# A decoder step on one core: level solves and state chain of the recurrent stage half a turn later

## The chip, the cores and the metric

One core of a Trainium2 chip runs the whole step. Its engines work side by side, each in the order of its own program, and meet at semaphores: TensorE (PE, matmuls into the eight banks of PSUM), VectorE (DVE), ScalarE (ACT), GpSimd (POOL), and SyncE (SP), which here only issues DMAs. The metric is the time of one execution in device microseconds, the median of several.

## What is computed

One step of a hybrid decoder layer for 1024 new tokens of one sequence and 8 x 8 tokens of eight running sequences:

```python
xn = rmsnorm(x, norm1_g); proj = xn @ w_in
conv_out = swish(layernorm(depthwise_conv31(glu(proj[:, :2*C_CONV]))))
r, k, v, w, a, g = ...          # token shift and small projections of the rest
for t in tokens:                # per head, state S is 64 x 64
    S = S * w_t + (S @ -kk_t) (kk_t * a_t)^T + v_t k_t^T
    y_t = S @ r_t
rwkv_out = (groupnorm(y) + bonus) * g
h = x + concat(conv_out, rwkv_out) @ w_out
h = h + hier_moe(rmsnorm(h))    # top-1 group, top-2 experts of 32
out = rmsnorm(h)
```

## The kernel before

The step runs in three stages: input projection and convolution (to about 362 us of the profile), the recurrence (362 to 634), then output projection, routing and experts. The change is in the second.

The recurrence is computed in chunks of 64 tokens, two chunks (c = 0, 1) to a tile of 128; there are nine tiles (NT = 9), the last with the 64 sample tokens, and eight heads in four pairs (CT = 4). Inside a chunk the recurrence is a triangular system. For tile j these steps follow one another:

- decay, iclr, key_norms, cumulate on PE, decay_tanh, iclr_tanh, exps, key_scale on ACT, keys and scaled_a_b on DVE, scaled_r_k on POOL: the inputs of the tile, scaled by cumulated decays (e_in, e_neg, e_ex, then bt, kt, AR).
- gram_and_values: products of the scaled rows and the transposed values; DVE masks them to PT (first_level), GB1 (first_gb) and, from the products of kt, GK (masked_k). key_tokens transposes bt and kt.
- The triangular matrix is inverted. Its diagonal 16 x 16 blocks go through DRAM to another layout: SP writes u_blocks (line 604) and reads them back (608, u_in); DVE inverts them (small_blocks, whole_blocks, lines 2645 to 2669); ACT makes a transposed copy (blocks_turned, 1075); SP writes x_blocks (613) and reads them back (618, inv_in). The function invert_blocks does this for j = 0, 1, ... strictly in order, so the u_blocks of tile j go out behind the reads of x_blocks of tile j - 1. Two doubling levels on PE (k = 4 and 5) then build the 64 x 64 inverse XF from the blocks; each level is a product, a mask on DVE (level_masks), a product, and copies on ACT (x_copies).
- The chain of states, chunk by chunk: rhs from keys and state (rhs_keys, rhs_state, rhs_copy), the solve (solve_u, u_copy), the new state (state_u on PE, new_state on DVE), and y from keys, state and u (y_keys, y_state, y_u, y_copy).
- Group norm of y (gn_centre, gn_square, gn_variance, gn_root, gn_inverse, y_scaled, to_channels, gn_affine), bonus (r_times_k on POOL, bonus, bonus_v), gate and gated.

The four compute engines have each a function turn(j), j = 1 to 7, and one for the first and the last turn. Turn j works on four tiles at once: inputs of tile j + 1, products and blocks of tile j, levels and whole chain of tile i = j - 1, and group norm and gate of tiles j - 2 and j - 3. The order inside a turn is written out by hand. On PE (lines 1960 to 2027): grams and values of j; decay and iclr; level 4 of i with the first rhs and the key products of j; key_tokens; level 5; key_norms; the first solve; to_channels; the first state; bonus; the second rhs; cumulate of j + 1; the second solve; gate; the second state. On DVE new_state(i, 0) stands between small_blocks and whole_blocks, and scaled_a_b behind whole_blocks; on ACT blocks_turned(j) stands behind exps, key_scale and the second u_copy.

Of the kernel before, what the change touches and what calls it, by code (L numbers as in the profile page):

```python
# [10 lines left out]
ALU = mybir.AluOpType  # L11
# [3 lines left out]
P = 128  # L15
# [56 lines left out]
def hybrid_decoder_step(nc, x_prompt, x_sample, state_conv, state_shift, state_wkv, norm1_g, w_in, conv_w, conv_b,  # L72
# [5 lines left out]
    with ctx:  # L78
# [25 lines left out]
        headmean = sb("headmean", [P, P])  # L104
# [77 lines left out]
        conv_rstd = [at(O_XR + 5 * D - SEQ, SEQ), at(O_HX + 10 * C, NS)]  # L182
# [18 lines left out]
        stat_gn = take(2 * NS)[:, NS:]  # L201
        gsum, gvar = stat_gn[:, 0:8], stat_gn[:, 8:16]
# [60 lines left out]
        blk_tmp = MM.rearrange("p c h n -> p (c h n)")[:, 0:C // 2]  # L263
# [165 lines left out]
        def decay_bank(j):  # L429
            return 6 if j else 7  # L430
# [24 lines left out]
        inv8_psum = sem("inv8_psum")  # L455

# [323 lines left out]
        def _(pool):  # L780
# [47 lines left out]
            for m, v in ((headsum, 1.0), (headmean, 1.0 / HD)):  # L828
                link(pool.memset(m[:, :], 0.0))
                link(pool.memset(m[0:64, 0:64], v))  # L830
                link(pool.memset(m[64:128, 64:128], v))
# [10 lines left out]
            def scaled_r_k(j):  # L842
# [7 lines left out]
                if r == P:  # L850
                    pool.tensor_copy(e_last[j % 3], e_in.rearrange("p h (c n) -> p h c n", c=2)[:, :, :, 63])
# [158 lines left out]
        def _(act):  # L1010
# [287 lines left out]
            def turn(j):  # L1298
                i = j - 1
# [16 lines left out]
                rhs_copy(2 * i + 1)  # L1316
                y_copy(i, 0, 2)
                exps(j + 1)
                key_scale(j + 1)
                u_copy(2 * i + 1)  # L1320
                blocks_turned(j)
                if j >= 2:
                    gn_square(j - 2)
                y_copy(i, 1, 3)

            def last_turn_of_prompt():
                j, i = NT - 1, NT - 2
                gn_root(j - 3)
                tok_copy(j, 0, vtok, 0)
# [158 lines left out]
        def _(pe):  # L1488
# [299 lines left out]
            def rhs_keys(i, c, hp):  # L1788
                return product(hp, chain(i, c, B_RHS), GK[i % 2][:, c, :, 0, :], vtok[i % 2][:, c, :, :], last=False,
# [6 lines left out]
            def state_keys(i, c, hp):  # L1796
                return product(hp, chain(i, c, B_S), ktok[i % 2][:, c, :, :], vtok[i % 2][:, c, :, :], last=False,
# [8 lines left out]
            def y_keys(i, c, hp):  # L1806
                return product(hp, banks(2 + c)[:, 0:256], GK[i % 2][:, c, :, 1, :], vtok[i % 2][:, c, :, :], last=False,
# [1347 lines left out]
```

## Time and profile before

| what | us |
|---|---|
| median of 3 runs | 1180.27 (1179.73 to 1181.55) |
| the profiled execution | 1184.61 |
| its span, first to last instruction | 1182.8 |
| TensorE busy in the span | 1074.6 (91%) |
| DVE, ScalarE, POOL busy | 665.6, 356.4, 213.6 |
| mean granted TensorE clock | 0.959 of 2.4 GHz |

The times in the rows are microseconds from the span's start. A timeline gives start, length, engine, line of the kernel, operation and shapes; in brackets stands how long the engine was idle before and what ended that. The chain of waits is followed back from the last instruction, at each step to what released it. SPq is SyncE's queue: its lengths are those of issuing, not of the transfers.

### The profile page before, as it was taken

To read this page: it belongs to the slowest core of one execution; us is meant where nothing else is said; L and a number is where in the kernel's file an instruction comes from. 1 tells how busy PE (TensorE), PEld (TensorE's weight loads), DVE (VectorE), ACT (ScalarE), POOL (GpSimd) and SP (SyncE) were. 2 spreads that over 40 slices of the span, in tenths; PEclk is the share of its full clock that TensorE was granted. 3 is DMA by queue.
4 is the path that set the end of the run, shared out by engine and by line. 5 is a ranking of instruction groups with operands and counts; after the bars stand their busy time and mean duration, and the time that the engine had idled before them with its cause. 6 is when DMAs were issued, how large, how long until landed. Compare 5 with 4: busy or idle time off the path is not lost.

```text
span 1182.8 us, 24194 instructions
## 1 busy us (share of the span) xinstructions
PE 1074.6 (91%) x9392; PEld 636.7 (54%) x9393; DVE 665.6 (56%) x1136; ACT 356.4 (30%) x691; POOL 213.6 (18%) x278
## 2 busy tenths in 40 slices
PE   7999999999997767777689999985999999999986
PEld 5666666666665766766685455554333333333342
DVE  6388999973668666666543321456434343343416
ACT  6000011101335555555432221113132323222324
POOL 4000000000011312222220011001333333242110
PEclk9999999999998888898999999986999999999999
DMA  9211111100000111111124322138898889999839
GB/s 277 65 35 36 36 36 44 33 27 22 1 1 8 23 21 19 18 19 20 20 48 188 106 63 71 45 120 339 326 377 317 323 311 342 414 406 404 329 115 389
DMA packets 97790, 171.44 MB, mean 145 GB/s; under 512 B 44490, under 2 KB 69249, under 8 KB 88419
## 3 DMA queue, kind: packets, MB, share of 16 engines
q1 hardware_dynamic: 90211, 152.31, 36.2%
q0 software_dynamic: 7488, 17.84, 4.3%
q8 instruction: 66, 1.08, 0.4%
q14 instruction: 25, 0.20, 0.1%
HBM read 153.64 MB, written 25.91 MB: 152 GB/s over the span
## 4 chain that ended last, share of the span: by engine, by line
PE 79%; DMA 8%; DVE 4%; SPq 3%; ACT 3%; issue 2%; POOLq 0%; DVEq 0%; ACTq 0%
PE ps L1688 27%; PE ps L2306 13%; PE ps L2156 9%; PE ps L2336 7%; PE ps L1704 7%; SPq L618 2%; DMA arena<-y_rows 2%; PE ps L2293 2%; DMA arena<-in_w_exp_up_dram 2%; DMA x_blocks<-arena 2%; PE ps L2186 1%; DMA arena<-x_blocks 1%; PE ps L1730 1%; DMA arena<-in_w_exp_down_dram 1%; ACT arena L1065 1%
## 5 line engine op out<-in xcount | busy, mean ns | idle before, releaser
L1688 PE MATMUL ps<-arena 128*128 128x384 f32 (+1 forms) x1032 | 316.6, 468 | 0.0
L1688 PEld LDWEIGHTS ps<-arena 128*128 128x128 f32 x1032 | 195.3, 190 | 118.0 <-issue 1.9
L2306 PE MATMUL ps<-arena 128*64 x416 | 188.5, 596 | 3.0 <-DVE arena L3040 1.4
L2309 PE MATMUL ps<-arena 128*64 128x512 f32 x416 | 188.5, 596 | 0.0
L2458 DVE SCALAR_TENSOR_TENSOR arena<-arena,cw 128x1024 f32<-128x1024 f32 x240 | 168.2, 777 | 0.4
L1704 PE MATMUL ps<-arena 64*64 64x64 f32 x2960 | 101.9, 240 | 57.6 <-DMA arena<-x_blocks 35.9
L1704 PEld LDWEIGHTS ps<-arena 64*64 64x64 f32 x2960 | 92.9, 153 | 63.8 <-issue 44.1
L2306 PEld LDWEIGHTS ps<-arena 128*64 128x64 f32 x416 | 54.4, 136 | 111.8 <-issue 111.6
L2156 PE MATMUL ps<-arena 128*128 128x512 f32 x256 | 113.1, 596 | 0.0
L2336 PE MATMUL ps<-arena 128*64 x208 | 96.5, 607 | 2.4 <-ACT arena L1443 2.4
L2339 PE MATMUL ps<-arena 128*64 128x512 f32 x208 | 96.5, 607 | 0.0
L2156 PEld LDWEIGHTS ps<-arena 128*128 128x128 f32 x256 | 47.5, 190 | 57.1 <-issue 57.0
L964 POOL DMA_INDIRECT late<-xn_rows,g_idx x24 | 65.9, 2744 | 20.4 <-POOL g_idx L961 20.4
L870 POOL COPY lastz<-arena 128x1 f32<-128x1 f32 x14 | 11.4, 813 | 318.0 <-ACT arena L1161 318.0
L1155 ACT ACTIVATE arena<-ps 128x768 f32<-128x768 f32 x14 | 11.4, 812 | 178.6 <-PE ps L1688 178.6
L3061 DVE COPY arena<-arena 128x4096 f32 x26 | 59.4, 2283 | 8.5 <-SPq L707 6.7
L3046 DVE TENSOR_TENSOR small<-ps,small 128x256 f32<-128x256 f32 x26 | 11.0, 424 | 89.6 <-ACT small L1427 89.6
L2336 PEld LDWEIGHTS ps<-arena 128*64 128x64 f32 x208 | 26.8, 138 | 53.0 <-issue 53.0
L3070 DVE COPY arena<-ps 128x256 f32<-128x256 f32 x26 | 11.0, 424 | 78.1 <-PE ps L2322 78.1
L1443 ACT ACTIVATE arena<-arena 128x2048 f32 x26 | 49.6, 1908 | 17.5 <-SPq L711 16.3
L2309 PEld LDWEIGHTS ps<-arena 128*64 128x64 f32 x416 | 54.4, 136 | 0.0
L1730 PE MATMUL ps<-arena 64*64 64x128 f32 x544 | 41.6, 313 | 6.9 <-DVE arena L2492 6.9
(370 smaller groups left out, 1490.3 us busy)
## 6 DMA issues: line engine op xcount, KB each, us to landing
arena<-in_w_exp_gate_dram SPq DMA_DIRECT2D x32, 1024.0 KB
arena<-in_w_exp_up_dram SPq DMA_DIRECT2D x32, 1024.0 KB
arena<-in_w_exp_down_dram SPq DMA_DIRECT2D x32, 1024.0 KB, 9.4
arena<-in_w_in_dram SPq DMA_DIRECT2D x22, 512.0 KB, 4.1
arena<-in_x_prompt_dram SPq DMA_DIRECT2D x16, 512.0 KB, 8.2
arena<-y_rows SPq DMA_DIRECT2D x8, 1024.0 KB, 16.3
arena<-in_w_out_dram SPq DMA_DIRECT2D x2, 2048.0 KB
xn_rows<-arena SPq DMA_DIRECT2D x8, 512.0 KB, 2.9
```

The source lines that it names most:

```text
L964: pool.indirect_dma_start(out=xg[b], out_offset=None, in_=xn2_rows, in_offset=bass.IndirectOffsetOnAxis(ap=g_idx[b][:, :], axis=0), bounds ...
L1443: act.activation(wd.rearrange("p c n -> p (c n)"), wring[:, bass.ds(slot, 1), 2 * DC * F:].rearrange("p a n -> p (a n)"), ACT.Copy)\
L1688: ins = pe.matmul(banks(proj_bank(q) + piece)[:, 0:n1 - n0], win[q % 6][:, c, :], xnT[:, c, n0:n1], start=(c == 0), stop=(c == DC - 1))
L1704: ins = pe.matmul(dst[h, hp * 64:hp * 64 + 64], lhs[k, hp, :], rhs[k, hp, :], start=alone or (first and hp == 0), stop=alone or last, skip ...
L1730: ins = pe.matmul(banks(2 + c)[half(p), hp * P:(hp + 1) * P], lhs[h, hp, t], AR[j % 3][h, hp, :, t], start=True, stop=True)
L2156: ins = pe.matmul(banks(2 * (i % 2) + half)[0:r, :], lhs, wout[c // CT][:, c % CT, half * 512:half * 512 + 512], start=(c == 0), stop=(c = ...
L2306: pe.matmul(banks(b)[0:HS, :], xgT[b][:, c, 0:HS], wring_gu[:, bass.ds(slot, 1), 0:2, c, :].rearrange("p a w f -> p (a w) f"), start=(c == ...
L2309: ins = pe.matmul(banks(b)[HS:P, :], xgT[b][:, c, HS:P], wgu[b][:, :, c, :], start=(c == 0), stop=(c == DC - 1))
L2336: pe.matmul(banks(5 + half)[0:HS, :], hT[:, c, 0:HS], wring[:, bass.ds(slot, 1), n0:n0 + 512].rearrange("p a n -> p (a n)"), start=(c == 0 ...
L2339: ins = pe.matmul(banks(5 + half)[HS:P, :], hT[:, c, HS:P], wd[:, c, half * 512:half * 512 + 512], start=(c == 0), stop=(c == 1))
L2458: dve.scalar_tensor_tensor(out=dst, in0=src, scalar=w, in1=dst, op0=ALU.mult, op1=ALU.add).then_inc(conv_tap, 1)
L3061: dve.tensor_copy(wgu[b].rearrange("p w c f -> p (w c f)"), wring[:, bass.ds(slot, 1), 0:2 * DC * F].rearrange("p a n -> p (a n)"))\
```

## The change

It moves work between the halves of a turn and between turns; what is computed stays. The levels of tile i = j - 1 stay in turn j, now in its second half. The chain of a tile is cut after its first rhs: the solves, the second rhs, both states and y of tile m = j - 2 stand in the first half of turn j, between grams, decay and iclr, bonus, to_channels and gate. cumulate(j + 1) becomes PE's last step of a turn. On DVE scaled_a_b comes ahead of whole_blocks, both at the end, and the two new_state are in the first half; on ACT blocks_turned(j - 1) follows the copy of the values of tile j; on POOL y_scaled follows r_times_k. For this vtok and GB1 get a third buffer, e_last a fourth, blk_tmp a place of its own (a constant that nothing reads goes), and the waits follow. The last turn begins with the same first half.

```diff
-stat_gn = take(2 * NS)[:, NS:]
-gsum, gvar = stat_gn[:, 0:8], stat_gn[:, 8:16]
+blk_tmp = take(2 * P)
+gsum, gvar = take(8), take(8)
 ...
-e_last = [take(CT, 2) for _ in range(3)]
+e_last = [take(CT, 2) for _ in range(4)]
 rn = take(NT, 8)
 ktok = [gain[:, c * C:(c + 1) * C].rearrange("p (c h n) -> p c h n", c=2, h=CT) for c in range(2)]
-GB1.append(at(O_EX + N, 2, CT, 64))
+off[0] = O_XR + 5 * D - SEQ
+vtok.append(take(2, CT, 64))
+GB1.append(take(2, CT, 64))
+GB8 = at(O_EX + N, 2, CT, 64)
 ...
+def value_rows(i):
+    return vtok[i % 3] if i < NT - 1 else vtok[0]
 ...
     for j in range(NT):
-        if j >= 3:
-            y_scaled(j - 3)
         if 1 <= j < NT - 1:
             r_times_k(j - 1)
         if j >= 3:
+            y_scaled(j - 3)
             y_plus_bonus(j - 3)
 ...
+    def first_half(j):
+        m = j - 2
+        if j >= 2:
+            u_copy(2 * m)
         if j >= 3:
             gn_root(j - 3)
         if j == 3:
             conv_root(2)
-        norms_wide(j + 1)
-        tok_copy(j, 0, vtok, 0)
-        iclr_tanh(j + 1)
+        if j < NT - 1:
+            norms_wide(j + 1)
+            tok_copy(j, 0, value_rows(j), 0)
+        if j >= 2:
+            blocks_turned(j - 1)
+        if j < NT - 1:
+            iclr_tanh(j + 1)
+        if j >= 2:
+            rhs_copy(2 * m + 1)
+        if j < NT - 1:
+            decay_tanh(j + 1)
+        if j >= 2:
+            y_copy(m, 0, 2)
+            u_copy(2 * m + 1)
+            if 3 <= j < NT - 1:
+                gn_affine(j - 3, 4)
+            y_copy(m, 1, 3)
+
+    def turn(j):
+        i = j - 1
+        first_half(j)
         rhs_copy(2 * i)
         x_copies(i, 4)
-        decay_tanh(j + 1)
-        tok_copy(j, 1, btok, tok_bank(j))
-        tok_copy(j, 2, ktok, 0)
+        tok_copy(j, 1, btok[j % 2], tok_bank(j))
+        tok_copy(j, 2, ktok[j % 2], 0)
         x_copies(i, 5)
-        u_copy(2 * i)
-        if j >= 3:
-            gn_affine(j - 3, 4)
-        rhs_copy(2 * i + 1)
-        y_copy(i, 0, 2)
         exps(j + 1)
         key_scale(j + 1)
-        u_copy(2 * i + 1)
-        blocks_turned(j)
         if j >= 2:
             gn_square(j - 2)
-        y_copy(i, 1, 3)
 
     def last_turn_of_prompt():
         j, i = NT - 1, NT - 2
-        gn_root(j - 3)
-        tok_copy(j, 0, vtok, 0)
+        first_half(j)
+        tok_copy(j, 0, value_rows(j), 0)
         powers_copy(0)
         rhs_copy(2 * i)
 ...
     def gram_and_values(j):
         for c in range(2):
-            if j >= 2:
-                pe.wait_ge(y_done, 2 * j - 3 + c)
 ...
     def second_state(i):
-        for hp in range(CT):
-            y_state(i, 1, hp)
         pe.wait_ge(u_done, 2 * i + 2)
         for hp in range(CT):
             ins = state_u(i, 1, hp)
         ins.then_inc(s_psum, 1)
+        for hp in range(CT):
+            y_state(i, 1, hp)
         for hp in range(CT):
             ins = y_u(i, 1, hp)
         ins.then_inc(y_psum, 1)
 ...
+    def chain_u(m):
+        n = 2 * m
+        pe.wait_ge(rhs_done, n + 1)
+        pe.wait_ge(x_done, level_count(m, 5, 1))
+        pe.wait_ge(tok_done, 3 * m + 5)
+        for hp in range(CT):
+            ins = solve_u(m, 0, hp)
+        ins.then_inc(u_psum, 1)
+
+    def chain_state(m):
+        n = 2 * m
+        pe.wait_ge(u_done, n + 1)
+        for hp in range(CT):
+            rhs_keys(m, 1, hp)
+            ins = state_u(m, 0, hp)
+        ins.then_inc(s_psum, 1)
+
+    def chain_rhs(m):
+        n = 2 * m
+        pe.wait_ge(gb_done, m + 3)
+        pe.wait_ge(s_done, n + 2)
+        for hp in range(CT):
+            y_keys(m, 0, hp)
+            ins = rhs_state(m, 1, hp)
+        ins.then_inc(rhs_psum, 1)
+        pe.wait_ge(rhs_psum, n + 2)
+        for hp in range(CT):
+            y_state(m, 0, hp)
+            y_keys(m, 1, hp)
+        for hp in range(CT):
+            ins = y_u(m, 0, hp)
+        ins.then_inc(y_psum, 1)
+
+    def first_half(j):
+        m = j - 2
+        if j >= 2:
+            chain_u(m)
+        scaled_ready(j)
+        if j < NT - 1:
+            gram_and_values(j)
+        else:
+            gram(j, bt, gb_psum)
+        if j >= 2:
+            chain_state(m)
+        if j < NT - 1:
+            if j == 1:
+                pe.wait_ge(cvar_done, len(PIECES))
+            if j >= 4:
+                pe.wait_ge(aff_done, j - 3)
+            decay(j + 1, decay_bank(j + 1))
+            pe.wait_ge(kk_done, 2 * j + 1)
+            iclr(j + 1)
+        if j >= 2:
+            chain_rhs(m)
+            second_u(m)
+        if j < NT - 1:
+            if j >= 3:
+                pe.wait_ge(decay_sum, j + 2)
+                to_channels(j - 3, 4)
+            bonus(j - 1)
+        if j >= 2:
+            second_state(m)
+        if 3 <= j < NT - 1:
+            pe.wait_ge(tok_done, 3 * j + 1)
+            gate(j - 3, 0)
+
     def turn(j):
         i = j - 1
         n = 2 * i
-        scaled_ready(j)
-        gram_and_values(j)
-        pe.wait_ge(kk_done, 2 * j + 1)
-        pe.wait_ge(s_sum, n)
-        decay(j + 1, decay_bank(j + 1))
-        iclr(j + 1)
-        if j == 1:
-            pe.wait_ge(cvar_done, len(PIECES))
-        if j >= 2:
-            pe.wait_ge(rk_used, j - 1)
-        if j >= 4:
-            pe.wait_ge(mix_done, j - 3)
+        first_half(j)
+        pe.wait_ge(iclr_done, j + 2)
+        key_norms(j + 1)
+        pe.wait_ge(decay_sum, j + 2)
+        pe.wait_ge(rk_used, j)
+        if j >= 3:
+            pe.wait_ge(aff_done, j - 2)
         free_for_rhs(i, 0)
         for c in range(2):
             x = level_in(i, 4, c)
 ...
         pe.wait_ge(gb_done, j + 1)
         for c in range(2):
             pe.wait_ge(mm_done, level_count(i, 4, c))
-            m, xt = MM[:, c, :, :], XX[:, 1, c, :, :]
+            if j >= 2:
+                pe.wait_ge(y_done, 2 * j - 3 + c)
+            mk, xt = MM[:, c, :, :], XX[:, 1, c, :, :]
             for hp in range(CT):
-                product(hp, banks(4 + c)[:, 0:256], xt, m, alone=True)
+                product(hp, banks(4 + c)[:, 0:256], xt, mk, alone=True)
                 key_gram = gram_of(hp, j, c, kt, other)
-                ins = product(hp, banks(4 + c)[:, 256:512], m, xt, alone=True)
+                ins = product(hp, banks(4 + c)[:, 256:512], mk, xt, alone=True)
             ins.then_inc(xx_psum, 1)
         key_gram.then_inc(gk_psum, 1)
-        pe.wait_ge(decay_sum, j + 2)
         pe.wait_ge(tok_done, 3 * j + 1)
+        if j >= 3:
+            pe.wait_ge(mix_done, j - 2)
         key_tokens(j)
         pe.wait_ge(rhs_done, n + 1)
         for c in range(2):
 ...
                     state_keys(i, 0, hp)
                 ins = product(hp, banks(4 + c)[:, 0:256], PT[i % 2][:, c, :, :], x, alone=True)
             ins.then_inc(yl_psum, 1)
-        pe.wait_ge(iclr_done, j + 2)
-        key_norms(j + 1)
         level_x(i, 5)
-        pe.wait_ge(tok_done, 3 * j + 2)
-        first_u(i)
-        if j >= 3:
-            to_channels(j - 3, 4)
-        else:
-            bonus(i)
-        first_state(i)
-        if j >= 3:
-            bonus(i)
-        second_rhs(i)
+        pe.wait_ge(tok_done, 3 * j + 3)
         cumulate(j + 1)
-        second_u(i)
-        if j >= 3:
-            gate(j - 3, 4)
-        second_state(i)
 
     def last_turn_of_prompt():
         j, i = NT - 1, NT - 2
-        scaled_ready(j)
-        gram(j, bt, gb_psum)
+        first_half(j)
+        pe.wait_ge(mix_done, j - 3)
 ...
     def whole_blocks(j):
-        if j:
-            dve.wait_ge(xx_psum, level_count(j - 1, 5, 1))
 ...
     def turn(j):
         first_level(j, mask_ar)
+        if j >= 2:
+            new_state(j - 2, 0)
         first_gb(j, mask_ar)
-        level_masks(j - 1, 4)
+        if j >= 3:
+            gn_inverse(j - 3)
         decay_add(j + 1)
         if j >= 2:
-            gn_centre(j - 2)
+            new_state(j - 2, 1)
+        bonus_v(j - 1)
+        level_masks(j - 1, 4)
+        keys(j + 1)
         if j >= 3:
-            gn_inverse(j - 3)
+            gated(j - 3, 0)
         masked_k(j, mask_ar)
         level_masks(j - 1, 5)
-        keys(j + 1)
+        if j >= 2:
+            gn_centre(j - 2)
         small_blocks(j)
-        new_state(j - 1, 0)
+        scaled_a_b(j + 1)
         whole_blocks(j)
-        bonus_v(j - 1)
-        scaled_a_b(j + 1)
-        new_state(j - 1, 1)
-        if j >= 3:
-            gated(j - 3, 4)
         if j >= 2:
             gn_variance(j - 2)
```

In the full diff PE's waits on y_done stand, in gram, only before the products of kt; first_gb(j) waits for y of tile j - 3 in place of j - 2; the copies of btok and ktok wait as before; decay uses banks 7, 6 and then 4; and the last turn on DVE has new_state of tile 6 ahead of level_masks, like the others.

## Rows read from the trace of the kernel before

**Rows 1.** The page, part 4: shares of the chain of work that ended last.

```profile
PE 79%; DMA 8%; DVE 4%; SPq 3%; ACT 3%; issue 2%; POOLq 0%; DVEq 0%; ACTq 0%
```

**Rows 2.** The chain in order of time (start, length, what), in the recurrent stage.

```profile
418.58 2.73 PE ps L1704 x62
445.92 2.73 PE ps L1704 x62
...
504.47 2.73 PE ps L1704 x62
...
520.86 1.11 PE ps L1659 x16
...
591.34 1.97 PE ps L1704 x32
```

**Rows 3.** Waits, 362 to 634 us: who waited for whom, total, times, longest.

```profile
PE ps L1704 <- DMA arena<-x_blocks: 35.9, 8, 6.5
```

**Rows 4.** Windows: busy time and instructions of each engine, granted clock, DMA share, GB/s.

```profile
499.70:504.40 4.70, 0.00 (x0) 0.00 (x0) 1.06 (x2) 3.62 (x8) 0.00 (x0) 1.00 0.33 31
504.40:507.90 3.50, 3.43 (x90) 3.46 (x94) 1.82 (x4) 0.38 (x1) 0.00 (x0) 0.51 0.17 19
```

**Rows 5.** Timeline of SyncE's queue (start, length in us), turns 3 and 5.

```profile
444.23 3.73 SPq L604 DMA_DIRECT2D u_blocks<-arena  x8
449.07 1.28 SPq L608 DMA_DIRECT2D arena<-u_blocks  x2
...
499.07 3.75 SPq L618 DMA_DIRECT2D arena<-x_blocks  x8
502.92 3.71 SPq L604 DMA_DIRECT2D u_blocks<-arena  x8
509.01 1.15 SPq L608 DMA_DIRECT2D arena<-u_blocks  x2
525.91 1.28 SPq L613 DMA_DIRECT2D x_blocks<-arena  x2
528.77 3.75 SPq L618 DMA_DIRECT2D arena<-x_blocks  x8
```

**Rows 6.** Timeline of TensorE, turn 5, the first piece of key_norms and part of level 5.

```profile
511.30 0.66 PE L1582 MATMUL ps<-ident,arena 128*128 128x128 f32 x4
...
513.03 0.79 PE L1704 MATMUL ps<-small,arena 64*64 64x64 f32 x18 [0.47 <-issue]
```

**Rows 7.** Timeline of DVE, turn 4's end and turn 5.

```profile
498.89 0.67 DVE L2692 TENSOR_REDUCE arena<-arena 128x8 f32<-128x512 f32 x1
...
513.83 0.17 DVE L2650 TENSOR_TENSOR arena<-arena 128x12 f32<-128x12 f32 x1
...
517.83 1.64 DVE L2663 TENSOR_TENSOR arena<-arena 128x256 f32<-128x256 f32 x1
...
519.96 0.59 DVE L2663 TENSOR_TENSOR arena<-arena 128x256 f32<-128x256 f32 x1
...
521.01 0.41 DVE L2669 TENSOR_REDUCE arena<-arena 64x32 f32<-64x256 f32 x1
...
523.18 1.31 DVE L2487 SCALAR_TENSOR_TENSOR arena<-arena 128x512 f32<-128x512 f32 x1 [1.04 <-issue]
```

**Rows 8.** Timeline of POOL, turn 5.

```profile
510.03 1.29 POOL L885 TENSOR_TENSOR arena<-arena 128x512 f32<-128x512 f32 x1
517.76 1.27 POOL L898 TENSOR_TENSOR arena<-arena 128x512 f32<-128x512 f32 x1 [6.43 <-ACT arena L1258]
522.68 1.27 POOL L848 TENSOR_TENSOR arena<-arena 128x512 f32<-128x512 f32 x1 [3.65 <-ACT arena L1132]
```

**Rows 9.** Timeline of ScalarE, turns 4 and 5.

```profile
499.60 0.30 ACT L1249 ACTIVATE arena<-arena,stat 128x8 f32<-128x8 f32 x1 [1.01 <-DVE arena L2692]
...
500.32 0.58 ACT L1210 ACTIVATE arena<-ps 128x512 f32<-128x512 f32 x1
...
525.25 0.63 ACT L1077 ACTIVATE arena<-arena 64x256 f32<-64x256 f32 x1
```

More of the change, by code:

```diff
@@ L103, in hybrid_decoder_step @@
         headsum = sb("headsum", [P, P])
-        headmean = sb("headmean", [P, P])
+        sample_std = sb("sample_std", [P, NS])
         head_sel = sb("head_sel", [P, CT, 8])
@@ L429, in decay_bank @@
         def decay_bank(j):
-            return 6 if j else 7
+            return (7, 6, 4)[min(j, 2)]
         def key_bank(j):
@@ L827, in _ @@
             select(seqmask[:, :, :], ALU.is_ge, ST - 1, 0, [[ST, SB], [-1, 64]])
[L828 to L831, printed above, removed]
+            link(pool.memset(headsum[:, :], 0.0))
+            link(pool.memset(headsum[0:64, 0:64], 1.0))
+            link(pool.memset(headsum[64:128, 64:128], 1.0))
             link(pool.memset(head_sel[:, :, :], 0.0))
@@ L1206, in tok_copy @@
                 act.wait_ge(tok_psum, 3 * j + m + 1)
-                if j >= 2:
+                if j >= 2 and (m or j == NT - 1):
                     act.wait_ge(y_psum, 2 * (j - 1))
+                elif j >= 3:
+                    act.wait_ge(y_psum, 2 * (j - 2))
                 nc_ = chunks_of(j)
-                act.activation(dst[j % 2][:, 0:nc_, :, :], banks(b)[:, 0:nc_ * CT * 64].rearrange(
+                act.activation(dst[:, 0:nc_, :, :], banks(b)[:, 0:nc_ * CT * 64].rearrange(
                     "p (c h n) -> p c h n", c=nc_, h=CT), ACT.Copy).then_inc(tok_done, 1)
@@ L1738, in gram @@
                 for c in range(chunks_of(j)):
-                    if j >= 2:
+                    if done is gk_psum and j >= 2:
                         pe.wait_ge(y_done, 2 * j - 3 + c)
@@ L1788, in rhs_keys @@
             def rhs_keys(i, c, hp):
-                return product(hp, chain(i, c, B_RHS), GK[i % 2][:, c, :, 0, :], vtok[i % 2][:, c, :, :], last=False,
+                return product(hp, chain(i, c, B_RHS), GK[i % 2][:, c, :, 0, :], value_rows(i)[:, c, :, :], last=False,
                                half=other)
@@ L1796, in state_keys @@
             def state_keys(i, c, hp):
-                return product(hp, chain(i, c, B_S), ktok[i % 2][:, c, :, :], vtok[i % 2][:, c, :, :], last=False,
+                return product(hp, chain(i, c, B_S), ktok[i % 2][:, c, :, :], value_rows(i)[:, c, :, :], last=False,
                                half=other)
@@ L1806, in y_keys @@
             def y_keys(i, c, hp):
-                return product(hp, banks(2 + c)[:, 0:256], GK[i % 2][:, c, :, 1, :], vtok[i % 2][:, c, :, :], last=False,
+                return product(hp, banks(2 + c)[:, 0:256], GK[i % 2][:, c, :, 1, :], value_rows(i)[:, c, :, :], last=False,
                                half=other)
@@ L1815, in y_u @@
             def y_u(i, c, hp):
-                return product(hp, banks(2 + c)[:, 0:256], GB1[i % 2][:, c, :, :], UU, first=False)
+                return product(hp, banks(2 + c)[:, 0:256], GB1[i % 3][:, c, :, :], UU, first=False)
             def free_for_rhs(i, c):
@@ L2115, in _ @@
             pe.wait_ge(u_done, n8 + 1)
-            heads(banks(4)[:, 0:256], GB1[2][:, 0, :, :], UU, first=False).then_inc(y_psum, 1)
+            heads(banks(4)[:, 0:256], GB8[:, 0, :, :], UU, first=False).then_inc(y_psum, 1)
             def new_states(hp):
@@ L2619, in first_gb @@
                 gb = ps[:, 2:2 + nc_, :].rearrange("p c (h e n) -> p c h e n", h=CT, e=2)
-                if j >= 2:
-                    dve.wait_ge(y_psum, 2 * (j - 1))
-                dve.tensor_tensor(GB1[j % 2 if j < NT - 1 else 2][:, 0:nc_], gb[:, :, :, 1, :], over(mask[:, 1, :], nc_), ALU.mult)\
+                if 3 <= j < NT - 1:
+                    dve.wait_ge(y_psum, 2 * (j - 2))
+                dve.tensor_tensor((GB1[j % 3] if j < NT - 1 else GB8)[:, 0:nc_], gb[:, :, :, 1, :], over(mask[:, 1, :], nc_), ALU.mult)\
                     .then_inc(gb_done, 1)
@@ L2768, in _ @@
             dve.tensor_tensor(inv_p, inv_u, eye2.unsqueeze(1).broadcast_to([P, CT, 64]), ALU.add).then_inc(pt_done, 1)
+            new_state(i8 - 2, 0)
+            first_gb(i8, mask_ar8)
+            gn_inverse(i8 - 3)
+            new_state(i8 - 2, 1)
             level_masks(i8 - 1, 4)
-            first_gb(i8, mask_ar8)
             gn_centre(i8 - 2)
-            gn_inverse(i8 - 3)
             masked_k(i8, mask_ar8)
```

23 lines of the change are left out of this document (9 added, 14 removed).

## The prediction, made before the change was run

> **What bounds the kernel now.** I read the profile from the outside in. The chain that ended last is TensorE for 79% of the span [rows 1], so the question is which stretch of it holds something else. In the recurrent stage (turns 1 to 8, 392 to 616 us) the chain of waits in order of time shows one thing recurring: TensorE's first product of the level solve of a turn, which I call X. It starts at 418.58, 445.92, 504.47 and 591.34 us in turns 2, 3, 5 and 8 [rows 2]. An early turn lasts 445.92 - 418.58 = 27.3 us, a late one 29.7 (the queue's read for X goes out at 499.07 and again at 528.77 [rows 5]), and the five from turn 3 to turn 8 take 591.34 - 445.92 = 145.4. The waits say what X waits for: the read of x_blocks, the inverted 16x16 blocks on their way back from DRAM, 35.9 us in eight waits [rows 3]. In 499.7 to 504.4 TensorE did nothing, DVE 1.06 us of work, and in the 3.5 us after it TensorE ran at a granted clock of 0.51, that is at 1.2 GHz [rows 4]. So each turn pays twice for that round trip: about 4.7 us of silence, and 3.5 us at half speed, worth up to 1.7 us.
>
> The queue's timeline gives the round trip. The two writes are issued at 525.91 and the reads at 528.77, as the write must land first: 2.9 us. From the first of eight read issues to X it is 504.47 - 499.07 = 5.4 us. Behind the reads the same queue starts the next tile's u_blocks write at 502.92, 3.85 us after the first read issue, and its read at 509.01, 6.1 us later (in turn 3 it was 449.07 - 444.23 = 4.8) [rows 5]. The x_blocks write waits for ScalarE's transposed copy of the blocks, 525.25 to 525.88 [rows 9]. DVE had finished the blocks at 521.42 [rows 7], so ScalarE's copy came 3.8 us later, held by exps, key_scale and u_copy, which stand ahead of it in that engine's order. What closes the loop is the rest: X, 16.4 us of products to cumulate at 520.86 [rows 2], then exps, key scale, turned copy, 8.3 us of DMA, X.
>
> **The change part by part.** No instruction of weight is added or removed; the work is dealt out anew. (a) The chain of a tile (second rhs, two solves, two states, y) leaves the path between level 5 and cumulate and goes to the first half of the next turn, between X's departure and arrival. (b) On ScalarE blocks_turned goes from behind key_scale to behind tok_copy of the values in the next turn, and whole_blocks goes behind scaled_a_b on DVE. (c) Three buffers are deepened and blk_tmp gets room of its own: this lifts the y_psum and xx_psum waits and costs nothing in time. (d) On POOL r_times_k comes ahead of y_scaled, so it now follows the two big products of scaled_r_k directly. (e) key_norms, gate and to_channels go to the first half; gated(j - 3) then has to be done before key_tokens, as both use bank 0.
>
> I put zero at the end of cumulate (before: 520.86 + 1.11 = 521.97 [rows 2]) and follow the two loops that can set a turn.
>
> The DMA loop runs through SyncE's queue, which works off x_blocks of the old tile, then u_blocks of the new. small_blocks is twelve linked instructions of 0.17 to 0.18 us that start 0.21 apart, 2.5 us [rows 7]. scaled_a_b, now ahead of whole_blocks, is 1.3 (two at 0.7; the 1.31 in the row at 523.18 holds a stall). whole_blocks took 521.42 - 517.83 = 3.6, with its small copy 3.8. In it one product took 1.64 where its twin took 0.59 [rows 7]: it began at 517.83, just after POOL's product of 517.76 to 519.03 [rows 8]; the scaled product at 523.18 stood likewise behind POOL's of 522.68 to 523.95. So DVE lost 1.05 us for one POOL product met. In the new order whole_blocks lies at about 3 to 8 us, and POOL does three products of 1.3 us in a row there (key products from 3.2, when key_scale ends, then r_times_k, 1.29 by the row at 510.03 [rows 8]). It has three instructions that can be held: no stall gives 2.75, three give 5.9; I take two, 4.9, since the first two POOL products certainly overlap. After it come the variance, 0.67 [rows 7], gn_root, norms_wide and tok_copy, 500.90 - 499.60 = 1.3, and blocks_turned, 0.63 [rows 9]: 2.65 with the waits between. Then 2.9 + 3.85 + 6.1 for the queue and the landing of the u_blocks read. For that the trace gives only bounds: more than its issue, 1.15, and less than 513.83 - 509.01 = 4.8, as small_blocks began right behind other DVE work [rows 5, 7]; I take 3.0, the middle. Sum: 2.5 + 1.3 + 4.9 + 2.65 + 2.9 + 3.85 + 6.1 + 3.0 = 27.2 us; with all terms low 22, all high 30.
>
> The rule of the Trainium skill that speaks against (b) and (d) is in SBUF — State Buffer, Who interferes with whom: DVE and GpSimd share a port pair under an exclusive lock, and a DVE instruction with two SBUF inputs waits out a whole GpSimd instruction that was there first, while a reduce never does. Those rows agree. Taken alone, the rule would allow three stalls, 28.2 in place of 27.2.
>
> The TensorE loop: scaled_a_b can start 523.18 - 521.97 = 1.2 us after zero [rows 2, 7]. From there 1.3 + 4.9 + 2.65 + 2.9 + 5.4 = 17.15, so X arrives at 18.35. From X to the end of level 5 it was 513.82 - 504.47 = 9.35 [rows 2, 6]; of this 1.7 goes if the clock is at 2.4 GHz by then, 0.65 for key_norms (511.30, now earlier [rows 6]), and 0.4 comes back for the wait for gated: 7.4. Nothing but cumulate, 1.1, follows. The turn is 18.35 + 8.5 = 26.85.
>
> Does the moved chain fit under the DMA? A group of four pairs of 64-wide products is 0.43 us on TensorE without its tail (the row at 513.03 is such a group with tail and hole, 0.79 [rows 6]); a 128-wide one like bonus or gate is 1.1, as cumulate [rows 2]. chain_rhs waits for first_gb, which is queued on DVE behind whole_blocks, variance, first_level, the first new state and itself, four steps of 0.65 to 0.9 as the one at 498.89 [rows 7]: 1.2 + 1.3 + 4.9 + 2.85 = 10.3 us after zero. TensorE, done with gram and decay at about 6, idles 4 us there. From 10.3 on I count chain_rhs 1.3, a wait of about 1.2 for ScalarE (blocks_turned, a table load and iclr_tanh stand ahead of rhs_copy), second_u 0.45, to_channels 0.9, bonus 1.1, second_state 1.3, gate 1.1 and key_norms 0.65: 8.0, so 18.3, right when X arrives. It fits with nothing to spare. An idle stretch of 4.7 us was followed by 3.5 us at 1.2 GHz [rows 4]; one of 4 us I take to do the same. Those 3.5 us then hit the chain, which makes it about 0.9 us late (the rest is hidden in the wait for ScalarE). So 27.75, and this loop binds, a little above the DMA loop's 27.2. I take 27.8 for a steady turn.
>
> What the new wait holds up: behind chain_rhs in TensorE's queue stand the whole rest of the chain and the levels, and DVE's new_state(m, 1), which level 4's rhs needs, waits for them. While TensorE waits, rhs_copy, y_copy and u_copy wait on ScalarE, all in the shade of the DMA as long as the sum above holds.
>
> **The early and the last turn.** Turn 1 has no chain to move out and turn 2 no group norm. The loop of the DMA starts with the first tiles too, and its 27.2 is what an early turn lasts already, 27.3 [rows 2]. So I give the first three X no gain, and no loss. From X of turn 3 to that of turn 8: four turns of 27.8 and one of 26.8 (the last tile has 64 tokens, its products are half as long) are 138.0 against 145.4: -7.4. In the last turn the 3.5 us at half clock after 591.34 should go, as the chain of tile 6 keeps TensorE busy before it: -1.0 of the possible 1.7; its own chain stays where it was. That makes -8.4; I give 0.6 back for the holes in TensorE's stream that no wait explains, as the 0.47 at 513.03 [rows 6]. Together -7.8 us.
>
> This is the difference of one profiled execution, 1182.8 us of span and 1184.61 in all, 4.3 us above the median of 1180.27; the stage is no part of that difference that I can see, so I take it off the median: 1172.5 us.
>
> **The rivals.** (1) POOL's products are met once only, or the clock doesn't fall in the first half. Then a turn is 26.2: 131 - 1 = 130 against 145.4, and 1165. For it: the twin at 519.96 took 0.59 with no product of POOL beside it [rows 7, 8], and a DVE instruction that is there first may as well hold POOL up. (2) The DMA loop binds: three stalls and a landing of 4.0 give 29.2, the old length; the gain turns into a queue wait and 1180 remains, less the 1 us of the last turn. For it: SyncE's queue is strictly serial, and turns with u_blocks writes over 6 us are the rule. (3) Slower: TensorE's clock. It decides from the point at which a turn is longer than 29.1, the mean of the five. If the granted clock, once fallen in the 4 us wait for first_gb, stays at 1.2 GHz over the whole chain (6.8 us of products, not 3.5), the chain is 2.7 us late and the levels start cold too, 0.8 more: 26.85 + 2.7 + 0.8 = 30.35. The early turns, 27.3 now, would lose 1.5 each. Five times 30.35 is 152, with that +9: 1189. Against it: the 3.5 us at half clock were all there were in that turn, after unbroken products [rows 4]; for it: the chain is not unbroken. On this, in TensorE: Matmul & The Clock Gate, What's actually happening, the Trainium skill says that the gate goes to half rate after idleness and back after sustained work; by it a chain with holes could stay slow, which is this rival.
>
> **How the numbers follow.** Forecast (a turn of 27.1 to 28.6; 1168 to 1177.5): 0.52. Rival 1: 0.15. Rival 2: 0.18. Rival 3 and the like: 0.15. A measurement of this kernel can tell about 0.2%, 2.4 us, from no change. Faster 0.67, same 0.18, slower 0.15. The range of eight in ten leaves out the outer part of rivals 1 and 3: 1164 to 1183.
>
> **What would show it.** After: X starts 27 to 28.5 us apart in turns 4 to 7, and TensorE's wait for x_blocks is under 1 us in place of 4.7. A granted clock of 0.5 stands about 11 us after cumulate, in the chain, and 1.0 at X. In whole_blocks two of three SBUF instructions show over 1 us. blocks_turned stands some 10.5 us after cumulate, held by whole_blocks and gn_root. small_blocks starts within 1 us of the landing of u_blocks. I am wrong if X still waits over 3 us for x_blocks (the DMA loop binds), or if the clock is at 0.5 at X as well.

## The result: slower, and the profile after

The changed kernel takes 1190.52 us, the median of four runs (1189.83 to 1192.58); the old one, beside it, 1180.91. The ratio is 1.0084 (95% interval 1.0066 to 1.0102): 10 us slower, where I had 1172.5 and a range to 1183. The profiled execution has a span of 1188.4 us, 5.6 more than before, at the same mean clock, 0.959; the difference is smaller there because the old kernel's profiled execution was about 4 us above its median.

The page of the kernel after, part 4, the answer to [rows 1]:

```profile
PE 75%; DVE 9%; DMA 6%; SPq 5%; issue 3%; ACT 2%; DVEq 0%; POOLq 0%; ACTq 0%
```

TensorE gave up 4 points of the chain that ends last and DVE took 5. The chain in order of time (start, length, what) answers to [rows 2]; X is now at L1720:

```profile
419.71 1.63 PE ps L1720 x64
...
448.80 1.63 PE ps L1720 x64
...
478.14 1.63 PE ps L1720 x64
...
511.69 1.19 PE ps L1720 x48
...
601.82 1.15 PE ps L1720 x32
```

From X of turn 3 to that of turn 8 it was 145.4 us and is 601.82 - 448.80 = 153.0, where 138.0 was predicted. The waits of the same stretch as in [rows 3] (who waits for whom, total us, times, longest):

```profile
PE ps L1746 <- DVE arena L2555: 33.2, 8, 6.1
...
PEld ps L1720 <- DVE arena L2685: 14.2, 7, 4.2
...
PE ps L1720 <- DMA arena<-x_blocks: 7.5, 7, 1.8
```

The wait for x_blocks, 35.9 us before, is down to 7.5 in seven. In its place TensorE's grams (L1746) wait 33.2 us for DVE's second scaled_a_b product (L2555), and the chain waits for first_gb (L2685). The wait has moved to DVE. DVE at the start of turn 5, the answer to [rows 7]:

```profile
486.55 0.42 DVE L2699 TENSOR_TENSOR arena<-ps,mask_lv 128x256 f32<-128x256 f32 x1 [2.05 <-PE ps L1720]
486.89 0.68 DVE L2745 TENSOR_REDUCE arena<-arena 128x8 f32<-128x512 f32 x1
487.60 0.69 DVE L2746 SCALAR_TENSOR_TENSOR arena<-arena 128x512 f32<-128x512 f32 x1
488.21 0.16 DVE L2713 TENSOR_TENSOR arena<-arena 128x12 f32<-128x12 f32 x1
...
489.70 1.13 DVE L2715 TENSOR_TENSOR arena<-arena 128x24 f32<-128x24 f32 x1
...
491.71 0.69 DVE L2550 SCALAR_TENSOR_TENSOR arena<-arena 128x512 f32<-128x512 f32 x1
492.32 1.75 DVE L2555 SCALAR_TENSOR_TENSOR arena<-arena 128x512 f32<-128x512 f32 x1
494.10 1.14 DVE L2722 COPY arena<-arena 64x32 f32<-64x32 f32 x1
495.27 1.59 DVE L2724 TENSOR_TENSOR arena<-arena 128x256 f32<-128x256 f32 x1
496.90 0.42 DVE L2728 TENSOR_REDUCE arena<-arena 128x32 f32<-128x256 f32 x1
497.35 0.59 DVE L2724 TENSOR_TENSOR arena<-arena 128x256 f32<-128x256 f32 x1
...
498.40 0.41 DVE L2730 TENSOR_REDUCE arena<-arena 64x32 f32<-64x256 f32 x1
```

And POOL beside it, the answer to [rows 8]:

```profile
489.52 1.27 POOL L852 TENSOR_TENSOR arena<-arena 128x512 f32<-128x512 f32 x1 [13.09 <-ACT arena L1135]
...
492.02 1.50 POOL L857 TENSOR_TENSOR arena<-arena 128x512 f32<-128x512 f32 x1 [1.09 <-ACT arena L1068]
493.60 1.60 POOL L864 TENSOR_TENSOR arena<-arena 128x512 f32<-128x512 f32 x1
495.16 1.26 POOL L889 TENSOR_TENSOR arena<-arena 128x512 f32<-128x512 f32 x1
```

Four POOL products, four held DVE instructions: the one of small_blocks at 489.70 took 1.13 where its like takes 0.18, the product of kt 1.75 against 0.69, the small copy 1.14 against 0.18, the first product of whole_blocks 1.59 against its twin's 0.59. That is 0.95 + 1.06 + 0.96 + 1.00 = 4.0 us in one unbroken DVE sequence, and each ends 0.04 to 0.55 us after a POOL product does (those end at 490.79, 493.52, 495.20 and 496.42). DVE's queue runs without a gap from 486.55 on. The two turns behind this one have four such stalls of 1 us each as well. In turns 2 to 4 three instructions are held, some for 0.5 us only: 2.0 us in all in turns 2 and 4, 2.4 in turn 3. The Trainium skill, SBUF — State Buffer, Who interferes with whom, says that the port pair shared by DVE and GpSimd is an exclusive lock, and that issue order decides who blocks: here that shows from both sides, as POOL's products also took 1.50 and 1.60 in place of 1.27.

The queue, the answer to [rows 5] (lengths are those of issuing):

```profile
501.42 1.28 SPq L618 DMA_DIRECT2D x_blocks<-arena  x2
504.29 3.99 SPq L623 DMA_DIRECT2D arena<-x_blocks  x8
508.38 4.79 SPq L609 DMA_DIRECT2D u_blocks<-arena  x8
514.29 1.55 SPq L613 DMA_DIRECT2D arena<-u_blocks  x2
...
535.80 4.79 SPq L623 DMA_DIRECT2D arena<-x_blocks  x8
```

X came 7.4 us after the first read issue (511.69 - 504.29) where it was 5.4, and in the next turn 6.35. For the clock, windows of turn 5 (busy us and instructions of PE, PEld, DVE, ACT, POOL; granted clock, DMA share, GB/s), the answer to [rows 4]:

```profile
494.10:498.70 4.60, 4.58 (x98) 4.46 (x98) 4.45 (x6) 0.00 (x0) 2.32 (x2) 0.50 0.02 4
501.58:504.40 2.82, 2.07 (x93) 1.80 (x97) 0.62 (x2) 2.81 (x7) 1.04 (x1) 1.00 0.19 52
504.40:511.60 7.20, 5.56 (x132) 5.06 (x124) 2.00 (x3) 3.31 (x9) 1.27 (x1) 1.00 0.24 24
511.70:520.40 8.70, 7.90 (x324) 7.46 (x326) 6.96 (x17) 3.58 (x10) 0.00 (x0) 1.00 0.11 25
```

Half rate lies in the grams and the first state products, behind the wait for scaled_a_b, and is over before chain_rhs, which starts at 501.58; at X the clock is full.

What DVE's sequence waits for changes in the course of the stage. At the start of turns 5 and 6 the chain that ended last comes to it from TensorE: small_blocks stands behind the masks of level 5 (486.55, which waited for the product at L1720) and gn_centre, and cumulate, which ends at 488.80, is no part of it. At the start of turns 7 and 8 it comes over SyncE's queue and the read of u_blocks; in turn 7 (start, length, what):

```profile
543.97 2.90 DMA u_blocks<-arena
546.89 0.50 SPq L613
547.44 3.00 DMA arena<-u_blocks
550.47 0.18 DVE arena L2713
```

Both ways run through the same DVE sequence with its stalls.

### The profile page after: what moved, and what is told of

It is laid out like the page before. It is cut to its first block, busy times and chain, and to the rows that moved or that the text cites. A ratio compares the mean times of both kernels' runs of the same rounds, so it can differ in the third digit from the quotient of the medians.

```text
span 1188.4 us, 24204 instructions
## 1 busy us (share of the span) xinstructions
PE 1078.1 (91%) x9392; PEld 638.2 (54%) x9393; DVE 675.9 (57%) x1136; ACT 355.7 (30%) x691; POOL 214.9 (18%) x275
## 4 chain that ended last, share of the span: by engine, by line
PE 75%; DVE 9%; DMA 6%; SPq 5%; issue 3%; ACT 2%; DVEq 0%; POOLq 0%; ACTq 0%
PE ps L1704 26%; PE ps L2369 15%; PE ps L2219 9%; PE ps L2399 8%; PE ps L1720 3%; SPq L623 2%; PE ps L2356 2%; PE ps L2434 2%; DVE arena L2724 1%; PE ps L2249 1%; DMA x_blocks<-arena 1%; PE ps L1746 1%; DVE arena L2715 1%; SPq L559 1%; DMA arena<-x_blocks 1%
## 5 line engine op out<-in xcount | busy, mean ns | idle before, releaser
L1720 PE MATMUL ps<-arena 64*64 64x64 f32 x2960 | 95.4, 230 | 25.7 <-DVE arena L2685 12.9
L2369 PEld LDWEIGHTS ps<-arena 128*64 128x64 f32 x416 | 54.6, 137 | 111.0 <-issue 111.0
L1720 PEld LDWEIGHTS ps<-arena 64*64 64x64 f32 x2960 | 86.3, 142 | 32.2 <-DVE arena L2685 14.2
L1746 PE MATMUL ps<-arena 64*64 64x128 f32 x544 | 47.3, 339 | 34.7 <-DVE arena L2555 33.2
L1746 PEld LDWEIGHTS ps<-arena 64*64 64x64 f32 x544 | 40.6, 172 | 36.8 <-DVE arena L2555 34.3
L2399 PEld LDWEIGHTS ps<-arena 128*64 128x64 f32 x208 | 26.8, 138 | 53.0 <-issue 53.0
```

The lines of the kernel that those rows point to most:

```text
L1720: ins = pe.matmul(dst[h, hp * 64:hp * 64 + 64], lhs[k, hp, :], rhs[k, hp, :], start=alone or (first and hp == 0), stop=alone or last, skip ...
L1746: ins = pe.matmul(banks(2 + c)[half(p), hp * P:(hp + 1) * P], lhs[h, hp, t], AR[j % 3][h, hp, :, t], start=True, stop=True)
L2369: pe.matmul(banks(b)[0:HS, :], xgT[b][:, c, 0:HS], wring_gu[:, bass.ds(slot, 1), 0:2, c, :].rearrange("p a w f -> p (a w) f"), start=(c == ...
L2399: pe.matmul(banks(5 + half)[0:HS, :], hT[:, c, 0:HS], wring[:, bass.ds(slot, 1), n0:n0 + 512].rearrange("p a n -> p (a n)"), start=(c == 0 ...
```

## The experiments

Theories: **P** (ports): POOL's products in the first half hold DVE in its longest in-order stretch, and that is the loss. **Q** (order): not the stalls but what stands ahead of scaled_a_b on DVE, above all gn_centre. **D** (queue): the DMA loop binds. **C** (clock): my rival 3. The expectations, written before each run, call P and Q together theory A, the transfers with TensorE's chain theory B. In the table a turn is a third of the time from the first small_blocks of tile 4 to that of tile 7, in the profiled execution. Ratios are to the old kernel on the same chip (1182.21 us for the first four, 1183.38 for the others). The old kernel has (572.9 - 485.2) / 3 = 29.2, the changed one (581.9 - 488.2) / 3 = 31.2.

| kernel | edit on | median us | ratio (95%) | turn | PE waits for x_blocks |
|---|---|---|---|---|---|
| pool_late | new | 1179.17 | 0.998 (0.9962 to 0.9998) | 28.7 | 5.9 in 6 |
| gn_early | new | 1192.24 | 1.0104 (1.006 to 1.0147) | 30.9 | 5.7 in 4 |
| both | new | 1175.89 | 0.9955 (0.9934 to 0.9977) | 28.8 | 6.2 in 6 |
| before_turned | old | 1167.76 | 0.9888 (0.9857 to 0.9919) | 26.6 | 7.9 in 6 |
| pool_order | new | 1190.52 | 1.0063 (1.0043 to 1.0084) | 30.4 | 7.6 in 5 |
| turned_first | new | 1193.5 | 1.0076 (1.0048 to 1.0105) | 30.6 | 2.8 in 2 |
| both_turned | new | 1169.73 | 0.9891 (0.9869 to 0.9913) | 27.3 | 1.6 in 1 |
| before_mid | old | 1171.58 | 0.9908 (0.9885 to 0.9931) | 27.5 | 18.5 in 6 |

**pool_late**: POOL's three later products of the first half start only when whole_blocks is done; nothing else moves.

```diff
+                if j >= 2:
+                    pool.wait_ge(blk_done, 2 * j - 1)
```

(in scaled_r_k, ahead of the two key products.)

> The changed kernel, but on POOL the two key products of a tile and r_times_k behind them wait until DVE has finished whole_blocks. Theory A (a turn is set by DVE's stretch from the level-5 masks through small_blocks, scaled_a_b and whole_blocks, with about 1 us lost to each POOL product met): three of four stalls go, whole_blocks ends about 3 us earlier, a turn takes 28 to 29 us in place of 31, and the time is 1174 to 1180. Theory B (the transfers and TensorE's chain bind, DVE's stalls are covered): within 2 us of the changed kernel, 1190. Theory C (the clock: TensorE runs at 1.2 GHz in the wrong place): no gain either, as the idle stretch stays.

DVE and then POOL in turn 6, one turn later than the rows above (the changed kernel has its four stalls in both):

```profile
515.03 1.13 DVE L2717 TENSOR_TENSOR arena<-arena 128x24 f32<-128x24 f32 x1
...
517.04 0.69 DVE L2552 SCALAR_TENSOR_TENSOR arena<-arena 128x512 f32<-128x512 f32 x1
517.65 0.68 DVE L2557 SCALAR_TENSOR_TENSOR arena<-arena 128x512 f32<-128x512 f32 x1
518.36 0.18 DVE L2724 COPY arena<-arena 64x32 f32<-64x32 f32 x1
518.58 0.59 DVE L2726 TENSOR_TENSOR arena<-arena 128x256 f32<-128x256 f32 x1
...
520.71 0.41 DVE L2732 TENSOR_REDUCE arena<-arena 64x32 f32<-64x256 f32 x1
```

```profile
514.86 1.27 POOL L852 TENSOR_TENSOR arena<-arena 128x512 f32<-128x512 f32 x1 [12.53 <-ACT arena L1137]
...
521.27 1.27 POOL L859 TENSOR_TENSOR arena<-arena 128x512 f32<-128x512 f32 x1 [5.01 <-DVE arena L2732]
```

From the first scaled_a_b product to the end of whole_blocks it is 521.12 - 517.04 = 4.1 us, against 498.81 - 491.71 = 7.1: the three stalls are gone, 3.0 us, and the turn is 2.5 shorter. The one product that still runs (514.86) still holds one instruction (515.03). The kernel goes from 1.0084 to 0.998, so this one wait gives back the whole loss against the old kernel, though none of the gain that I had predicted. P holds for that loss. C falls: the half rate is still there, and the gain came all the same. The window of the grams in it (columns as above):

```profile
517.70:522.00 4.30, 3.61 (x96) 3.62 (x96) 4.09 (x10) 1.77 (x4) 0.73 (x1) 0.60 0.02 4
```

**gn_early**: gn_centre(j - 2) ahead of level_masks(j - 1, 4).

```diff
+                if j >= 2:
+                    gn_centre(j - 2)
                 level_masks(j - 1, 4)
...
                 level_masks(j - 1, 5)
-                if j >= 2:
-                    gn_centre(j - 2)
```

> The changed kernel, but DVE does gn_centre ahead of the level-4 masks, where it was idle for 1.8 to 2.9 us, and no longer between the level-5 masks and small_blocks. Theory A: 1.3 us less in each of six turns, if the stalls don't move: 1182 to 1185. Theories B and C: 1190, as before.

No gain, where 1182 to 1185 was expected. DVE is free for small_blocks earlier, but small_blocks then waits for the landing of u_blocks (7.5 us in six waits; 1.3 in two in the changed kernel), and in turn 6's first half four stalls are still there. What looked like pure queueing on DVE had the DMA right behind it. Q alone falls.

**both**: the two together.

> Both edits on the changed kernel: POOL's key products behind whole_blocks, gn_centre ahead of the level-4 masks. Theory A: they add up until something else binds; about 4 us a turn less than the changed kernel, 27 us a turn, 1167 to 1174, under the kernel before. If the DMA loop of 27.2 us binds first, the sum falls short by 1 to 3 us. Theories B and C: 1188 to 1190.

0.9955 against pool_late's 0.998, with intervals that overlap: what gn_early adds, 0.25% by the medians, is not clear of noise, 1175.89 us is more than the 1167 to 1174 expected, and the profiled turns are alike (28.8 and 28.7).

**before_turned**: the old kernel with one line moved: ScalarE's copy of the blocks as soon as they are there.

```diff
+                blocks_turned(j)
                 exps(j + 1)
                 key_scale(j + 1)
                 u_copy(2 * i + 1)
-                blocks_turned(j)
```

> The kernel before, with one line moved: on ScalarE blocks_turned stands ahead of exps and key_scale instead of behind them. The x_blocks write can leave 3.8 us earlier at the price of 0.5 us for exps. If the old turn of 29.7 us was a loop through exps, key_scale and this copy, a turn falls to about 26 to 27.5 us (DMA loop 27.2) and TensorE no longer idles 4.7 us: 1160 to 1168. If the old turn was set elsewhere (DVE or TensorE's chain), nothing moves: 1179 to 1181.

ScalarE and the queue in turn 5, the answers to [rows 9] and [rows 5]:

```profile
511.09 0.65 ACT L1077 ACTIVATE arena<-arena 64x256 f32<-64x256 f32 x1 [0.17 <-DVE arena L2669]
```

```profile
511.77 1.28 SPq L613 DMA_DIRECT2D x_blocks<-arena  x2
514.63 3.75 SPq L618 DMA_DIRECT2D arena<-x_blocks  x8
```

The copy starts 0.17 us after whole_blocks, not 3.8; the wait for x_blocks falls from 35.9 to 7.9 us, the turn from 29.2 to 26.6, and 1.1% is gained. What the change wanted, it could have had from one line in one engine's order. The clock goes with it: TensorE now waits 1.1 us ahead of the X at 520.13 in place of 4.8, and from there to 524 the granted clock is 1.00, where it was 0.51 behind X before [rows 4].

**pool_order**: part (d) undone, y_scaled ahead of r_times_k again.

```diff
+                if j >= 3:
+                    y_scaled(j - 3)
                 if 1 <= j < NT - 1:
                     r_times_k(j - 1)
                 if j >= 3:
-                    y_scaled(j - 3)
                     y_plus_bonus(j - 3)
```

> The changed kernel, with POOL's old order: y_scaled ahead of r_times_k. r_times_k then no longer follows the two key products, and the first product of whole_blocks meets nothing. Theory A (DVE's stretch with its port stalls): 1.0 us less a turn, six turns, so 1184 to 1186 where DVE binds and less where the read of u_blocks binds. Theory B (transfers and chain bind): 1190.

The ratio can't be told from the changed kernel's, and the 1184 to 1186 expected of theory A was missed. In turn 6's first half three stalls are left, these two and the kt product's behind them (1.75):

```profile
520.43 1.17 DVE L2716 TENSOR_TENSOR arena<-arena 128x24 f32<-128x24 f32 x1
...
522.91 1.70 DVE L2551 SCALAR_TENSOR_TENSOR arena<-arena 128x512 f32<-128x512 f32 x1
```

r_times_k is not the point by itself: the other products stay, and small_blocks now starts 519.36 - 515.70 = 3.7 us after the issue of the u_blocks read, for which it waits. That the DMA loop takes what the fourth stall gave is argued from this: the waits for u_blocks are only 1.9 us in five.

**turned_first**: ScalarE's copy of the blocks right behind the first u_copy, ahead of gn_root.

```diff
                 if j >= 2:
                     u_copy(2 * m)
+                    blocks_turned(j - 1)
...
-                if j >= 2:
-                    blocks_turned(j - 1)
```

> The changed kernel, with blocks_turned ahead of gn_root on ScalarE, right behind the first u_copy. The x_blocks write leaves 2 us earlier, TensorE's chain does not move. If the transfers alone set X: 2 us less a turn, 1178 to 1180. If TensorE's chain ends 0.5 to 1.7 us before X, as the trace of the changed kernel shows, X can only come that much earlier: 0.5 to 1.7 us a turn, 1181 to 1187. Theory A in its pure form (nothing behind whole_blocks matters): 1190.

The copy starts at once (503.97, whole_blocks done 503.94), the wait for x_blocks is 2.8 us in two, and the kernel is no faster: all three expectations named less than 1193.5. X comes at 515.72, 11.8 us after whole_blocks where it was 12.9, and what it now waits for is TensorE's own stream:

```profile
506.70 1.93 PE L1719 MATMUL ps<-arena 64*64 64x64 f32 x80 [2.48 <-DVE arena L2684]
510.00 0.27 PE L1719 MATMUL ps<-arena,gain 64*64 64x64 f32 x2 [1.37 <-ACT arena L1232]
...
515.19 0.60 PE L1597 MATMUL ps<-ident,arena 128*128 128x128 f32 x4
515.72 0.50 PE L1719 MATMUL ps<-arena 64*64 64x64 f32 x17
```

The chain waits 2.5 us for first_gb (1.3 in the changed kernel), which is behind whole_blocks on DVE, and 1.4 for rhs_copy, and from there runs unbroken through key_norms into X. A late turn is 0.6 us shorter, but turns 1 to 4 are longer (the small_blocks of tile 0 to that of tile 4: 113.6 us against 111.2); why, I haven't separated.

**both_turned**: the three edits pool_late, gn_early and turned_first together.

> The changed kernel with all three edits: POOL's key products behind whole_blocks, gn_centre ahead of the level-4 masks, blocks_turned ahead of gn_root. If the gains add: 1176 less 1 us a turn, 1168 to 1171, then about equal to the kernel before with blocks_turned moved (1167.8). If TensorE's chain or the u_blocks read binds: 1173 to 1176.

0.9891, a turn of 27.3. By itself pool_late is worth 1.0 points, gn_early and turned_first nothing; together they are worth 1.9, as expected. On top of the other two, turned_first is worth 0.6 points, clear of noise (0.9891 against 0.9955). DVE in turn 6's first half:

```profile
512.41 1.19 DVE L2551 SCALAR_TENSOR_TENSOR arena<-arena 128x512 f32<-128x512 f32 x1 [0.74 <-ACT arena L1138]
513.53 0.68 DVE L2556 SCALAR_TENSOR_TENSOR arena<-arena 128x512 f32<-128x512 f32 x1
514.24 0.18 DVE L2723 COPY arena<-arena 64x32 f32<-64x32 f32 x1
514.45 0.61 DVE L2725 TENSOR_TENSOR arena<-arena 128x256 f32<-128x256 f32 x1
```

small_blocks is done and DVE waits for ScalarE's exp: scaled_a_b starts 512.41 - 511.1 = 1.3 us after cumulate, because its input came and not because DVE came free. That is the 1.2 that I had predicted for the change.

**before_mid**: the old kernel with blocks_turned between exps and key_scale.

```diff
                 exps(j + 1)
+                blocks_turned(j)
                 key_scale(j + 1)
                 u_copy(2 * i + 1)
-                blocks_turned(j)
```

> The kernel before, with blocks_turned between exps and key_scale: the copy leaves ScalarE about 2 us earlier than before and 1.6 later than ahead of exps. If the old turn is a plain loop through this copy, the gain is the part of the delay that goes, 2 of 3.8 us: 1172 to 1175. If ScalarE's order acts by a threshold (for example by the clock falling or not), it is near one of the ends, 1168 or 1181.

0.9908 and a turn of 27.5, with the x_blocks wait at 18.5, between the old kernel's and before_turned's. In the old kernel the turn follows the place of this one copy; the two ratios, 0.9908 and 0.9888, have intervals that overlap, so the order of these two kernels rests on the traces.

## Why the prediction was wrong, by its own steps

The turn from 488.80 (end of cumulate) to 520.33, beside my terms:

| term | predicted | measured |
|---|---|---|
| zero to scaled_a_b | 1.2 | 2.9 |
| scaled_a_b and whole_blocks | 1.3 + 4.9 | 7.1 |
| variance, gn_root, copies, blocks_turned | 2.65 | 2.6 |
| x write | 2.9 | 2.9 |
| first read issue to X | 5.4 | 7.4 |
| X to end of cumulate | 8.5 | 8.64 |
| chain late through half clock | 0.9 | 0 |
| turn | 27.75 | 31.5 |

So the turn missed by 3.8 us, mainly 2.0 in the read of x_blocks, 1.7 in the start of scaled_a_b, 0.9 in the stalls behind it, less the 0.9 for the clock that did not come.

**The step that failed first** is "scaled_a_b can start 1.2 us after zero". I took that from a row in which DVE had been idle and waited for the exp. For the new order I didn't ask whether DVE is free: masks of level 5, gn_centre and small_blocks stand ahead of it, and they end at 491.67. It starts 2.9 us after zero in turns 5 and 6 and 3.3 in turn 7; in turn 4, where it did wait for the exp, 1.3. The predicted DVE sequence had to be followed as a third loop, like TensorE's and the queue's. pool_late doesn't mend this term in turn 6: there too scaled_a_b starts 2.9 after cumulate (517.04 and 514.1), one stall of small_blocks among it. The term alone is not the loss: in turn 5 of gn_early it is 1.3, and the kernel is no faster, as the DMA loop stands behind it.

**The stalls** were found, priced rightly (1.05 us predicted, 0.95 to 1.06 measured), and miscounted: four in turns 5 to 7 where I had two (turns 2 to 4 lost 2.0 to 2.4 us to them). I gave whole_blocks two of three, which is what it had in turn 5, 4.7 us against my 4.9; I gave small_blocks and scaled_a_b none, though their instructions too have two SBUF inputs, and each had one. POOL's first product follows the first exp, which comes about when cumulate ends, and so falls into small_blocks, now at that very place; the kt product meets the second. Without stalls whole_blocks takes 4.08 - 1.3 = 2.8 in pool_late, as the 2.75 of my bound.

**The landing** of the x_blocks read, 5.4, was read from a time when TensorE and POOL did nothing and DVE 1.06 us. It measured 7.4 and 6.35 in the two turns, 533.5 - 526.6 = 6.9 in pool_late, and in before_turned 520.13 - 514.63 = 5.5 in turn 6 and 6.2 to 6.4 in four others in which X waited for it. Mostly it is the issue of the eight reads, 3.75 then and 4.5 to 4.9 in the turns with 6.0 to 6.5, where one issue of the eight takes 1.2 to 1.5 us and the others 0.45. Turn 5 is the exception: its issues take 3.99, the last one ends at 508.28 and X follows 3.4 us later; TensorE was done 1.7 before X. I should have put a range above 5.4, as the DMAs now go out while TensorE is at work. That the issue or the landing is slower because the engines are busy is argued, not shown.

**The DMA loop**, 27.2 in my sum, was mis-sized in the same places. From the small_blocks of turn 6 to that of turn 7 it took 550.47 - 519.68 = 30.8: two stalls more than counted, 2.0; u_blocks issued 4.9 us after the first read issue (540.69 - 535.80) in place of 3.85; and its read landing after 3.6 (550.47 - 546.89) in place of 3.0.

**What held.** The chain fits under the DMA by a hair, as computed: key_norms ends at 509.96 in turn 5, 1.7 before X, and turned_first shows it touching. The x write, the copies on ScalarE and the 8.5 behind X were right within 0.15. Half clock stands in the first half and full clock at X; it fell earlier than I said, in the wait for scaled_a_b, and cost less, since DVE's queue, not TensorE, sets first_gb. Neither of my two signs of being wrong came up (X waited at most 1.8 us for x_blocks, and the clock there was full): neither could show a turn made long on DVE.

**Early and last turn.** "No gain, and no loss" for the first three X: X of turn 1 came 1.1 us late, that of turn 3 448.80 against 445.92, 2.9 late. From X of turn 8 to the first product of the output projection it was 44.9 us before and is 41.4, a gain of 3.5 where I had 1.0. Of this, 2.4 is the clock: the first 134 products took 6.33 us at a granted clock of 0.58 before, and take 3.94 at 1.00. Of the 33.5 us between 478.14 and 511.69, 1.84 are a hole in TensorE's stream that no wait explains ("issue" in the chain, at 483.99); my 0.6 for all holes was low.

**The rivals.** Rival 3 gives 1189, near the 1190.5 measured, and is wrong: its turn at half clock doesn't exist, the clock is 1.00 from 501.58 on. Rival 2 had the right loop for turns 6 and 7 and too small a price, 29.2 against 30.8: it had one stall fewer, and the queue's issue of the x_blocks reads 1 us shorter. I had no rival that made DVE itself the bound, though DVE is where two of the moved pieces, scaled_a_b and whole_blocks, were lined up one behind the other. The change does what it was made for: the x_blocks wait is nearly gone. It was bought with a longer path through DVE.

**What stays open**: why X follows the first read issue by 6.0 to 7.4 us; the 1.84 us hole; why turned_first loses in the early turns.

## What to carry to other kernels

When a step is moved, walk through the in-order queue of every engine it lands on and ask when that engine comes free, not only when the input is there; write a loop for each. Count each product of GpSimd against the whole DVE stretch beside it, since stalls of 1 us on the path took back a hidden round trip of 4.7: without three of the four, the kernel was level with the old one. Before rebuilding an order to hide a wait, try the one line that starts the round trip earlier: before_turned gained 1.1% with it, as much as the new order with all three repairs.

## What the runs showed of the hardware

A POOL product of 1.27 us holds even a DVE copy of 64x32 (0.18 becomes 1.14) and is itself held, to 1.50 and 1.60, when DVE was first. The products of small_blocks, 0.18 us each, are held as well (to 1.13), which my sum had left out. The eight reads of x_blocks, issued one behind the other on SyncE, took 3.75 us in the old kernel and up to 4.9 in the changed one; the cause is open. Gains of nearly equal loops don't add: of three edits two show nothing alone, and with the third they nearly double its gain.
